# Paged attention caches: value pages asked for from ScalarE's queue, key pages from SyncE's

## What was changed

The value pages are no longer asked for by SyncE but by ScalarE, in its program between its copies and exponentials: all 16 pages of sample 0 at the head of the function's ScalarE part, and for each later sample eight pages behind the copy of the previous sample's output row (phase 3) and eight at the end of the step after it (phase 4). The wait on `s_pv` that stood before SyncE's value loads is the one that the copy of the output row has already. Both engines load page numbers in one call for four.

```diff
             @block.sync
             def _(e):
-                pages = []
-
                 def load_k(b):
                     for j in range(NQ):
+                        k = b * NPG + QG * j
+                        _, four = nc.values_load_multi_w_load_instructions(m.pages[0:1, k:k + QG], engines=(mybir.EngineType.SP,),
+                                                                           min_val=0, max_val=POOLPG - 1)
                         for g in range(QG):
-                            k = b * NPG + QG * j + g
-                            pages.append(e.value_load(m.pages[0:1, k:k + 1], min_val=0, max_val=POOLPG - 1))
                             if g == 0 and b:
                                 e.wait_ge(k_tr, NQ * b + j - 3)
                             e.dma_start(kpg[:, j, g, :].unsqueeze(1),
-                                        m.cache_k[0, ds(pages[k], 1)].rearrange("a t h d -> t a (h d)")).then_inc(k_in[j], 16)
-
-                def load_v(b):
-                    if b:
-                        e.wait_ge(s_pv, b)
-                    for g in range(NPG):
-                        e.dma_start(vpg[:, g, :].unsqueeze(1),
-                                    m.cache_v[0, ds(pages[b * NPG + g], 1)].rearrange("a t h d -> t a (h d)")).then_inc(v_in, 16)
+                                        m.cache_k[0, ds(four[g], 1)].rearrange("a t h d -> t a (h d)")).then_inc(k_in[j], 16)
 
                 load_k(0)
                 for b in range(1, DEC_B):
                     load_k(b)
-                    load_v(b - 1)
-                load_v(DEC_B - 1)
...
             @block.scalar
             def _(e):
+                def load_v(b, c):
+                    for j in range(2 * c, 2 * c + 2):
+                        k = b * NPG + QG * j
+                        _, four = nc.values_load_multi_w_load_instructions(m.pages[0:1, k:k + QG], engines=(mybir.EngineType.Activation,),
+                                                                           min_val=0, max_val=POOLPG - 1)
+                        for g in range(QG):
+                            e.dma_start(vpg[:, QG * j + g, :].unsqueeze(1),
+                                        m.cache_v[0, ds(four[g], 1)].rearrange("a t h d -> t a (h d)")).then_inc(v_in, 16)
+
+                for c in range(2):
+                    load_v(0, c)
                 for n in range(2 * H):
...
                         e.copy(orow[:], b_pv).then_inc(s_ov, 1)
+                        if b + 1 < DEC_B:
+                            load_v(b + 1, 0)
+                    b = sample_at(n, 4)
+                    if b is not None and b + 1 < DEC_B:
+                        load_v(b + 1, 1)
```

## The computation

```python
# cache_k, cache_v: (1, 160 pages, 128 tokens, 4 heads, 64); page_table: (8 samples, 16 pages)
def fox_attend(q, cq, qpos, k_all, v_all, c_allT):
    s = jnp.einsum('bqhd,bkhd->bhqk', q, k_all).astype(F32) * (HEAD_DIM ** -0.5)
    s = s + jnp.swapaxes(cq, 1, 2)[..., None] - c_allT[:, :, None, :]
    mask = jnp.arange(k_all.shape[1])[None, :] <= qpos[:, None]
    p = jax.nn.softmax(jnp.where(mask, s, -jnp.inf), axis=-1)
    return jnp.einsum('bhqk,bkhd->bqhd', p.astype(v_all.dtype), v_all)
```

## The kernel as it stood

| | |
|---|---|
| time, median of 3 runs (lowest to highest) | 1273.06 us (1272.94 to 1277.38) |
| span of the profiled execution, first to last instruction | 1278.1 us (it has no time of its own beside the span) |
| TensorE busy / granted clock over the span | 1100.9 us (86%) / 0.911 |
| FoX loop, 460 to 676 us: TensorE, VectorE, ScalarE busy | 187.7, 121.7, 75.7 us of 216 |
| FoX loop: granted TensorE clock, DMA share | 0.87, 0.49 |
| key pages / value pages, issue to landing (median) | 2.0 / 2.4 us |
| TensorE's waits for value pages in the loop | 3.9 us, 2 times |

### One profiled run, no edit

The page is one execution under the profiler, slowest core; times in us unless marked ns, Lnnn a source line. Parts: engine busy times, 40 slices in busy tenths (PEclk is TensorE's granted clock), DMA queues, the critical chain, the costliest instruction groups (busy, mean ns, idle before and its releaser), DMA issues. The chain is left out here.

```text
span 1278.1 us, 17736 instructions
## 1 busy us (share of the span) xinstructions
PE 1100.9 (86%) x6099; PEld 885.6 (69%) x6099; DVE 818.4 (64%) x1034; ACT 550.0 (43%) x671; POOL 285.4 (22%) x207
## 2 busy tenths in 40 slices
PE   0699999679819978898887999769999999999995
PEld 0588999669616654555654888557888888888883
DVE  0660199929685455555563433578888888988881
ACT  1321322123272242333344221037778777877772
POOL 3120222200160000000000000001554455444532
PEclk9999999889857667879996999959999999999997
DMA  5210111110110235555526421178999999966642
GB/s 146 88 35 17 50 50 36 48 43 10 31 35 4 60 95 174 167 156 154 162 68 218 185 99 66 58 307 337 374 319 320 390 389 390 314 209 197 191 104 34
DMA packets 96783, 195.85 MB, mean 153 GB/s; under 512 B 18507, under 2 KB 72112, under 8 KB 84412
## 3 DMA queue, kind: packets, MB, share of 16 engines
q1 hardware_dynamic: 86284, 162.81, 36.4%
q0 software_dynamic: 7776, 27.99, 8.5%
q10 hardware_dynamic: 2656, 4.19, 1.0%
HBM read 209.12 MB, written 23.89 MB: 182 GB/s over the span
## 5 line engine op out<-in xcount | busy, mean ns | idle before, releaser
L2176 PE MATMUL ps<-low,hgT_hi 128*128 128x512 f32 x352 | 140.1, 398 | 0.0
L202 PE MATMUL ps<-hT_hi,wz_hi 128*128 128x352 f32 x384 | 126.7, 330 | 0.0
L202 PE MATMUL ps<-hT_hi,wz_lo 128*128 128x352 f32 x384 | 125.0, 326 | 0.0
L202 PE MATMUL ps<-hT_lo,wz_hi 128*128 128x352 f32 x384 | 124.6, 325 | 0.0
L2094 DVE TENSOR_TENSOR low<-wg,wg_hi 128x2048 fp32r<-128x2048 f32 x44 | 100.6, 2287 | 10.0 <-PE ps L2177 9.0
L2113 DVE TENSOR_TENSOR low<-wd,wd_hi 128x2048 fp32r<-128x2048 f32 x44 | 100.1, 2286 | 1.1 <-ACT wd_hi L2027 1.1
L1981 POOL DMA_INDIRECT out_y_rows<-yo,scol x22 | 55.7, 2531 | 199.2 <-ACT yo L2044 170.4
L2104 DVE TENSOR_TENSOR low<-wu,wu_hi 128x2048 fp32r<-128x2048 f32 x44 | 98.7, 2284 | 0.0
L379 ACT COPY Z<-ps 128x352 f32<-128x352 f32 x48 | 21.8, 453 | 169.9 <-PE ps L202 169.9
L459 DVE SCALAR_TENSOR_TENSOR Z<-Z,tapT 128x1023 f32<-128x1023 f32 (+29 forms) x60 | 89.9, 1540 | 2.3
L1553 POOL DMA_DIRECT2D normed_rows<-h x9 | 4.9, 544 | 374.9 <-DVE h L1616 374.9
(11 more groups left out here) (439 smaller groups left out, 2561.2 us busy)
## 6 DMA issues: line engine op xcount, KB each, us to landing
wg<-in_exp_w_gate SPq DMA_DIRECT2D x44, 1024.0 KB
wu<-in_exp_w_up SPq DMA_DIRECT2D x44, 1024.0 KB
wd<-in_exp_w_down SPq DMA_DIRECT2D x44, 1024.0 KB
kpg<-in_cache_k SPq DMA_DIRECT2D x128, 128.0 KB, 2.0
vpg<-in_cache_v SPq DMA_DIRECT2D x128, 128.0 KB, 2.4
wz<-in_w_in SPq DMA_DIRECT2D x16, 512.0 KB, 4.3
out_y_rows<-x SPq DMA_DIRECT2D x9, 512.0 KB, 2.6
x<-in_x_prompt SPq DMA_DIRECT2D x8, 512.0 KB, 12.0
```

The source lines that it names most:

```text
L202: i = e.matmul(out, a, b, start=(k == n == 0), stop=(k == len(pairs) - 1 and n == 2))
L2176: e.matmul(ps[:, 2 * b + n, :], hgT_hi[:, k, :], low(b, c)[:, k - c * KC // 2, :], start=False, stop=False)
```

## Timing with the edit

Change in run time: +3.4%.

The changed kernel takes 1315.62 us (median of 4 runs, 1314.07 to 1324.97) against 1274.30 us for the kernel before in runs beside it: a ratio of 1.0342, 95% interval 1.0305 to 1.0378. It is slower by 41.3 us, inside the range of the prediction and beyond its point.

A forecast was written before the change was run, and what follows sets the result against it. TensorE, busy 188 of 216 us, was taken to bound the loop. Second halves 31 us plus 8 us ahead of the loop minus 12 us recovered gave 27 us slower: 1300 us, range 1276 to 1324.

The forecast's parts named there:

- SyncE was nearly saturated: In the loop, freeing SyncE recovers at most 3.9 us of value-page waits plus 8 us of low clock, 12 us in all.
- The first half of a sample's pages: Behind the output row's copy: eight issues of about 5.3 us nearly fit ScalarE's 5.35 us idle time.
- The second half costs 4.5 us a sample: Behind the exponential: TensorE stands still some 4 us, 1.5 absorbed, 2 of low clock added; seven times, 31 us.
- Ahead of the loop 8 us: Sample 0's 16 pages (about 10.6 us) stand before copies pacing TensorE's spreading of forget sums; some 8 us paid once.
- The other side that the prediction named: Issues cost ScalarE far less than SyncE and fall into its idle time: 1262 us; chance of faster 0.13.

## Review

### Why the prediction was right

The kernel became slower because ScalarE, which now asks for the value pages in its program order, has its queue taken for 6.5 us or more by each sample's second eight pages, just before a copy that TensorE waits for: TensorE's waits for that copy rose from 9.1 to 38.3 us, and its clock fell behind them. With those second halves alone given back to SyncE the kernel took 1276.0 us instead of 1315.6; with the first halves alone given back, 1312.4 us.

- *SyncE was nearly saturated, and the waits for values came from that: a gain of 12 us, waits of 3.9 us and the low clock behind them.* Right. Page numbers loaded four at a time, with all pages still from SyncE, gave 1263.1 us against 1272.0 us for the kernel before beside it, 8.9 us, and no wait for values. In the profiles TensorE idles 2.9 us less in the loop, so most of the gain is clock.
- *The first half of a sample's pages nearly fits into ScalarE's idle time* and was put at nothing. Nearly right: with the first halves given back the kernel took 1312.4 us, 3 us less, which is within the spread of the runs. But with the second halves given back the loop was 4.3 us longer than with all pages from SyncE, and TensorE waited 3.2 us of that behind a copy of keys that stood behind the first halves.
- *The second half costs 4.5 us a sample, seven times: 31 us.* Right in mechanism, too small. Against the run with the second halves given back the loop was 40.2 us longer, 5.7 us a sample. TensorE's wait came out as forecast, some 4 us against 4.2, but by luck: the half was priced at 5.3 us and lasted 6.5 us undisturbed and 7.1 us on average (four numbers in one call were taken to cost as much as one, 0.56 us, and cost ScalarE 1.25 us), and the slack at its place was taken as the idle time there, 0.56 and 0.74 us, and is near 2.8 us. Number loads alone (2.4 us) cost nothing there, eight issues alone (4.3 us) 12 us, both 46 us. What was mis-sized in the sum is the rest: of each wait 0.9 us were absorbed and not 1.5 us (the largest of TensorE's other waits, for VectorE's maxima, shrank from 11.7 to 4.8 us), and the low clock added 2.5 us and not 2.
- *Ahead of the loop 8 us.* 9.75 us: TensorE stood for 9.3 us behind sample 0's sixteen issues. Giving these to SyncE removed that wait, but won back only 3 to 7 us: with them ahead of sample 1's keys ScalarE's copies held TensorE 2.8 us longer in the loop than in the changed kernel, and with them behind these keys TensorE waited 2.2 us for the values besides.
- The terms as measured, 9.75 ahead of the loop, 40.2 for the second halves, 4.3 for the first and -8.9 for SyncE, make 45.4 us. That is 4 us above the 41.3 us between the medians; the terms mix profiles with medians, and the profiled execution of the changed kernel came to the function 3.5 us sooner, for no reason that is shown. The prediction had 8 + 31 - 12 = 27 us.

The other side that the prediction named, cheap issues in ScalarE's idle time and 1262 us, didn't come about on ScalarE, but it is what GpSimd gives: all value pages from its idle queue, 1262.5 us. So two queues did not disturb each other; the loss was the place in ScalarE's program.

The Trainium skill ("DMA: Bandwidth & Descriptors", section "Issuing engines are not separate DMA queues") says that starting DMAs from several engines saves only the sequencer's time for initiating them, "which is usually small relative to the DMA itself". The trace agrees on the first part and shows the second from another side: an issue of 0.34 us is small beside 2.6 us from issue to landing, and yet the queues' time for issues and number loads was the source of both the gain and the loss here. The same page ("Latency and other measured facts") puts the floor of one `tensor_load` at about 600 ns; in the kernel before one page number took 0.57 us on SyncE with the register instructions behind the load, which agrees, but the load instruction alone took 0.27 us, so as a floor of the instruction the figure does not hold here.

### What to carry to other kernels

Before a DMA issue goes to a compute engine, look at what that engine does next and who waits for it: a piece of issues costs nothing up to the slack at its place, and beyond that each microsecond stalls the waiter and may take its clock down as well. Price number loads and issues together, as either alone may hide in the slack. An idle engine (here GpSimd) or fewer stops on the queue that has them all (numbers in fours) gave the gain without the price.

### What the runs showed of the hardware

- Four page numbers in one call cost 1.36 us on SyncE and 1.25 us on ScalarE, one number 0.57 us on SyncE: cheaper by number, not one price per call.
- ScalarE issues DMAs while its previous instruction still runs: issues stood inside the 0.98 us of the exponential, and the number load before them lay under the copies ahead of it. The slack of a place is therefore more than the idle time in front of the next instruction: near 2.8 us, where the kernel before showed 0.56 us idle ahead of the key copy and 0.74 us ahead of the copy behind it.
- Short waits cost more than they last: without 3.9 us of waits for values the kernel took 8.9 us less; the second halves brought 22.9 us of idle time and 17.3 us more of busy time at the lower clock for the same 1,432 products.
